# Block products of a feed-forward stage: spread between ordinary slots, with sums of weight blocks made by adding transfers

### Which function is being tuned?

```python
def first_block(x, ...):
...
        u = rms_norm(h, mix_pre_gain[l])
        p = jnp.einsum("bsd,de->bse", u, w_in[l])
...
        mixed = jnp.concatenate([y_a, y_b], axis=-1)
        o = jnp.einsum("bse,ed->bsd", mixed, w_out[l])
        h = h + rms_norm(o, mix_post_gain[l])

        m = rms_norm(h, mlp_pre_gain[l])
        z = jnp.square(jax.nn.relu(jnp.einsum("bsd,df->bsf", m, w_up[l])))
        z = jnp.einsum("bsf,fd->bsd", z, w_down[l])
        h = h + rms_norm(z, mlp_post_gain[l])

def hybrid_layer(x, g_mix, w_in, q_gain, k_gain, w_branch, w_out, g_ffn, w_gu, w_down, rel_bias):
    B, S, _ = x.shape
    h = rmsnorm(x, g_mix)
    proj = h @ w_in
...
    x = x + merged @ w_out

    h2 = rmsnorm(x, g_ffn)
    gu = h2 @ w_gu
    x = x + (jax.nn.silu(gu[..., :D_FF_2]) * gu[..., D_FF_2:]) @ w_down
    return x
```

### What does the change do?

The seven products of a quad pair no longer stand in one run: an ordinary slot of the pair's gate columns follows each of the first six. The products are taken in another order, since the sums are now built otherwise: there are three `quad_raw` buffers, loaded as before by SyncE's queue (gate block of slot 0, up block of slot 1, gate block of slot 1), and the sums are made by four transfers a pair that GpSimd issues, each adding 512 KB of `w_gu` from memory onto a buffer. Buffer 0 takes three, one after another; buffer 1 takes one. VectorE's four sums are gone. The places of the loads, of the transposes, of the cutting in planes, of joining and rounding, and of the steps that finish gate and up move with it.

In the order of use in a pair (`feed_forward_slots`) and in the buffers:

```diff
             if quad:
-                kind += [(f, None) for f in range(QUAD)]
+                for f in range(QUAD):
+                    kind += [(f, None)] + [(None, r + f)] * (f < SPU - Q0)
             n = 2 * (SPU - Q0 if quad else SPU)
-            kind += [(None, r + i) for i in range(n)]
+            kind += [(None, r + i) for i in range(n // 2 if quad else 0, n)]
...
-        quad_raw = at("quad_raw", 156, [P, 2, 2, KS, W])
+        quad_raw = at("quad_raw", 156, [P, 3, KS, W])
```

SyncE's queue:

```diff
-                if i == 0:
-                    if quad_of(p):
-                        sp.wait_ge(lo_ready, FF_PAIR[p - 1][0] + QUAD)
-                    else:
-                        sp.wait_ge(slot_used, G_FF)
-                sp.dma_start(quad_raw[:, i // 2, i % 2], gate_up(b, j, i % 2, i // 2)
+                if quad_of(p) == 0:
+                    sp.wait_ge(slot_used, G_FF)
+                else:
+                    sp.wait_ge(lo_ready, FF_PAIR[p - 1][0] + (13, 11, 7)[i])
+                sp.dma_start(quad_raw[:, i], gate_up(b, j, int(i == 1), int(i > 0))
                              ).then_inc(quad_in[i], 16)
...
-                        if j and i == n:
+                        if j and i == (10 if quad else n):
                             turn_planes(X_FF + b * NCH + j - 1, "ff")
                         load_ff(r + i, gate_up(b, j, unit, s))
-                        if j < FF_PAIRS[b] - 1 and 4 <= i < 8:
-                            load_quad(p + 1, i - 4)
+                        if j < FF_PAIRS[b] - 1 and (i if quad else i - 4) in (7, 9, 10):
+                            load_quad(p + 1, {7: 2, 9: 1, 10: 0}[i if quad else i - 4])
```

TensorE, where `quad_pair` takes the place of `quad_slots` and `after_quad` (`other_slot` holds the 12 matmuls of an ordinary slot, as the inner loops of `after_quad` did):

```diff
+                quad_product(g, tp[:, 0, :], tile_of(0, 0))
                 pe.wait_ge(evacuated, u - 1)
...
+                other_slot(g + 1, 0, 2)
                 pe.wait_ge(evacuated, u)
...
+                quad_product(g + 2, acc[:, 1, 0, :], sum_of(3), stop=False)
+                other_slot(g + 3, 0, 3)
+                quad_product(g + 4, po[:, :], sum_of(0))
+                other_slot(g + 5, 0, 4)
+                quad_product(g + 6, acc[:, 0, 0, :], tile_of(1, 0), start=False, stop=False)
+                other_slot(g + 7, 0, 5)
+                quad_product(g + 8, tp[:, 1, :], sum_of(2))
+                other_slot(g + 9, 0, 6)
+                quad_product(g + 10, sc[:, :], sum_of(1))
+                other_slot(g + 11, 0, 7)
+                quad_product(g + 12, acc[:, 0, 1, :], tile_of(1, 1), start=False)
                 for s in range(Q0, SPU):
...
+                    other_slot(g + 13 + s - Q0, 1, s)
```

ScalarE, `use` and `ff_block`:

```diff
-                    i, need = ((0, None), (2, None), (0, 1), (1, 2), (0, 3), (2, 4), (3, None))[f]
-                    if need is None:
+                    i, added = ((0, 0), (1, 0), (0, 1), (2, 0), (0, 2), (1, 1), (0, 3))[f]
+                    if added == 0:
                         act.wait_ge(quad_in[i], 16 * (q + 1))
+                    elif i == 0:
+                        act.wait_ge(whole_sum, 16 * (3 * q + added))
                     else:
-                        act.wait_ge(quad_sum, 4 * q + need)
-                    src = quad_raw[:, i // 2, i % 2]
+                        act.wait_ge(outer_sum, 16 * (q + 1))
+                    src = quad_raw[:, i]
...
-                    uses(g + 5, g + 16)
-                    if j:
-                        join(j - 1)
-                    uses(g + 16, g + 17)
-                    if j:
-                        rounded(j - 1)
-                    uses(g + 17, g + 18)
+                    uses(g + 5, g + 18)
                     act.wait_ge(evacuated, u + 2 * j + 1)
...
                     a_.then_inc(silu_done, 1)
-                    uses(g + 18, g + 19 + RING)
+                    if j:
+                        join(j - 1)
+                    uses(g + 18, g + 19)
+                    if j:
+                        rounded(j - 1)
+                    uses(g + 19, g + 19 + RING)
```

VectorE loses `quad_add` with its four calls, and in `ff_block` (the three additions to `parts_ff` move later in the same way):

```diff
-                    uses(g + 4, g + 8)
+                    uses(g + 4, g + 5)
                     if j:
                         gated_product(j - 1)
-                    uses(g + 8, g + 9)
+                    uses(g + 5, g + 13)
                     if j:
                         part_planes("ff", zz, (z_ready, z + j))
-                    uses(g + 9, g + 11)
...
+                    uses(g + 15, g + 17)
+                    dve.wait_ge(rs_ok, 6)
                     dve.wait_ge(combined, 3 * q + 2)
+                    dve.wait_ge(slot_used, g + 13)
+                    nc.vector.tensor_tensor(ev[:, 0], acc[:, 0], parts_ff[:, 0::2], ALU.add
+                                            ).then_inc(evacuated, 1)
```

GpSimd, behind its last memset:

```diff
+            for p in range(1, len(FF_PAIR)):
+                b, j, g = p // 4, p % 4, FF_PAIR[p][0]
+                pool.wait_ge(lo_ready, g + 1)
+                pool.dma_start(quad_raw[:, 0], gate_up(b, j, 1, 0), accum_op=ALU.add
+                               ).then_inc(whole_sum, 16)
+                pool.wait_ge(lo_ready, g + 3)
+                pool.dma_start(quad_raw[:, 1], gate_up(b, j, 1, 0), accum_op=ALU.add
+                               ).then_inc(outer_sum, 16)
+                pool.wait_ge(lo_ready, g + 5)
+                pool.wait_ge(whole_sum, 16 * (3 * quad_of(p) + 1))
+                pool.dma_start(quad_raw[:, 0], gate_up(b, j, 1, 1), accum_op=ALU.add
+                               ).then_inc(whole_sum, 16)
+                pool.wait_ge(lo_ready, g + 9)
+                pool.wait_ge(whole_sum, 16 * (3 * quad_of(p) + 2))
+                pool.dma_start(quad_raw[:, 0], gate_up(b, j, 0, 1), accum_op=ALU.add
+                               ).then_inc(whole_sum, 16)
```

More of the change, by code:

```diff
@@ L279, in build_program @@
         wide_zero = sem("wide_zero")
-        quad_in = [sem(f"quad_in{i}") for i in range(4)]
-        quad_sum = sem("quad_sum")
+        quad_in = [sem(f"quad_in{i}") for i in range(3)]
+        whole_sum = sem("whole_sum")
+        outer_sum = sem("outer_sum")
         x_form = sem("x_form")
@@ L492, in _ @@
                     load_ff(r + i, w_dn2[:, b * KT + KS * s:b * KT + KS * s + KS, j * W:(j + 1) * W])
-                    if b < 2 and 20 <= i < 24:
-                        load_quad(4 * b + 4, i - 20)
+                    if b < 2 and i in (20, 23, 26):
+                        load_quad(4 * b + 4, {20: 2, 23: 1, 26: 0}[i])
             for j in range(NCH - 1):
@@ L796, in tile_of, with sum_of, other_slot, quad_pair @@
                         a_lo[:, KS * half_:KS * half_ + KS, tk * P:(tk + 1) * P])
-            def quad_slots(p, u):
+            def sum_of(n):
+                return x_hi[:, n], x_lo[:, n]
+            def other_slot(g, unit, s):
+                pe.wait_ge(lo_ready, g + 1)
+                for k in range(KS):
+                    for tk in range(TT):
+                        kt, out = KS * s + k, acc[:, unit, tk, :]
+                        xh, xl = (part[:, kt, tk * P:(tk + 1) * P] for part in (a_hi, a_lo))
+                        wh, wl = w_hi[:, g % RING, k, :], w_lo[:, g % RING, k, :]
+                        first = s == Q0 and k == 0 and (unit, tk) != (1, 0)
+                        last = s == SPU - 1 and k == KS - 1 and (unit, tk) != (0, 1)
+                        nc.tensor.matmul(out, xh, wl, start=first, stop=False)
+                        nc.tensor.matmul(out, xh, wh, start=False, stop=False)
+                        mm = nc.tensor.matmul(out, xl, wh, start=False, stop=last)
+                mm.then_inc(slot_used, 1)
+            def quad_pair(p, u):
                 g, _, _ = FF_PAIR[p]
@@ L812, in quad_slots @@
-                quad_product(g, 5, acc[:, 0, 1, :], *tile_of(1, 1), True)
-                pe.wait_ge(evacuated, u)
-                quad_product(g, 6, acc[:, 1, 0, :], x_hi[:, 3], x_lo[:, 3], True)
-            def after_quad(g0, unit):
-                for s in range(Q0, SPU):
[L819 to L830, removed]
-                    mm.then_inc(slot_used, 1)
+                other_slot(g + 1, 0, 2)
@@ L840, in ff_block @@
                     if quad:
[L841 to L843 removed]
+                        quad_pair(p, u + 2 * j)
                         continue
@@ L1923, in _ @@
                 part_planes("mix", h[:, :, j], (h_ready, 2 * NCH + j + 1))
-            def quad_add(q, n, to, one, other):
-                nc.vector.tensor_tensor(quad_raw[:, to // 2, to % 2], quad_raw[:, one // 2, one % 2],
-                                        quad_raw[:, other // 2, other % 2], ALU.add
-                                        ).then_inc(quad_sum, 1)
             def use(g):
                 f, r = FF_KIND[g - G_FF]
-                if f is None:
-                    src = raw[:, r % RING]
-                else:
-                    q = quad_of(max(p for p in range(len(FF_PAIR)) if FF_PAIR[p][0] <= g))
-                    i = (0, 2, 0, 1, 0, 2, 3)[f]
-                    src = quad_raw[:, i // 2, i % 2]
-                    if f == 4:
```

(14 more changed lines are left out.)

51 lines of the change are left out of this document (18 added, 33 removed).

### What did one profiled run look like?

One profiled execution on the slowest core, in us unless ns is written; L12 is line 12 of the kernel. 1 busy time (PEld: TensorE's weight loads), 2 busy tenths in 40 slices (PEclk: granted clock), 3 DMA queues, 4 the chain that ended last, 5 costly groups with the idle time before them and its releaser, 6 DMA issues.

```text
span 2485.6 us, 28783 instructions
## 1 busy us (share of the span) xinstructions
PE 2466.3 (99%) x10957; PEld 2038.9 (82%) x10957; DVE 1608.4 (65%) x1743; ACT 1409.5 (57%) x1716; POOL 67.0 (3%) x78
## 2 busy tenths in 40 slices
PE   9999999999999999999999999999999999999999
PEld 8888888888888888888888888888787888788887
DVE  5988576556555565666577645556587567866774
ACT  6886566455455465556666644546555445554453
POOL 0110000000000000011100000000000000000000
PEclk9999999999999999999999999999999999999999
DMA  8997668677677676577766666667757765575755
GB/s 287 262 268 205 203 191 223 208 215 226 195 210 209 192 218 196 161 222 213 218 185 206 193 196 202 203 187 221 223 167 212 232 198 185 172 222 183 237 176 169
DMA packets 348554, 515.34 MB, mean 207 GB/s; under 512 B 113840, under 2 KB 114152, under 8 KB 348168
## 3 DMA queue, kind: packets, MB, share of 16 engines
q1 hardware_dynamic: 343592, 496.63, 66.1%
q0 software_dynamic: 4688, 16.93, 3.0%
q10 hardware_dynamic: 144, 0.01, 0.0%
HBM read 476.52 MB, written 4.47 MB: 194 GB/s over the span
## 4 chain that ended last, share of the span: by engine, by line
PE 89%; DVE 6%; DMA 2%; ACT 2%; issue 1%; SPq 1%; POOL 0%; DVEq 0%; ACTq 0%; POOLq 0%
PE acc L531 26%; PE acc L533 26%; PE acc L532 26%; DVE w_lo L1945 3%; PE acc L829 3%; PE acc L828 3%; PE acc L827 3%; DMA raw<-w_gu_dram 1%; DVE quad_raw L1928 1%; ACT w_hi L1282 1%; DMA planesT_mix<-planes_mix 0%; ACT joined_ff L917 0%; SPq L366 0%; DVE ev L2027 0%; PE tp L567 0%
## 5 line engine op out<-in xcount | busy, mean ns | idle before, releaser
L1371 DVE TENSOR_TENSOR w_lo<-raw,w_hi 128x1024 fp32r<-128x1024 f32 x628 | 761.2, 1224 | 539.6 <-ACT w_hi L880 539.0
L880 ACT ACTIVATE w_hi<-raw 128x1024 fp32r<-128x1024 f32 x628 | 659.3, 1059 | 639.1 <-PE acc L533 628.4
L531 PE MATMUL acc<-w_lo,a_hi 128*128 128x512 f32 x1664 | 652.2, 392 | 4.0 <-DVE a_lo L1420 3.2
L533 PE MATMUL acc<-w_hi,a_lo 128*128 128x512 f32 x1664 | 648.7, 390 | 0.0
L532 PE MATMUL acc<-w_hi,a_hi 128*128 128x512 f32 x1664 | 648.5, 390 | 0.0
L531 PE MATMUL acc<-w_lo,b_hi 128*128 128x512 f32 x1104 | 430.0, 389 | 0.3 <-DVE w_lo L1371 0.3
L532 PE MATMUL acc<-w_hi,b_hi 128*128 128x512 f32 x1104 | 429.5, 389 | 0.0
L533 PE MATMUL acc<-w_hi,b_lo 128*128 128x512 f32 x1104 | 429.5, 389 | 0.0
L1945 DVE TENSOR_TENSOR w_lo<-raw,w_hi 128x1024 fp32r<-128x1024 f32 x220 | 267.3, 1223 | 184.2 <-ACT w_hi L1282 183.3
L1282 ACT ACTIVATE w_hi<-raw 128x1024 fp32r<-128x1024 f32 x220 | 232.0, 1059 | 250.4 <-PE acc L533 111.8
L531 PEld LDWEIGHTS acc<-w_lo,a_hi 128*128 128x128 f32 x1664 | 313.1, 188 | 69.4 <-DVE a_lo L1420 3.7
(11 more groups left out here) (259 smaller groups left out, 1900.8 us busy)
## 6 DMA issues: line engine op xcount, KB each, us to landing
raw<-w_in_dram SPq DMA_DIRECT2D x272, 512.0 KB, 4.5
raw<-w_down_dram SPq DMA_DIRECT2D x216, 512.0 KB, 4.2
raw<-w_gu_dram SPq DMA_DIRECT2D x136, 512.0 KB, 4.6
raw<-w_up_dram SPq DMA_DIRECT2D x128, 512.0 KB, 3.8
raw<-w_out_dram SPq DMA_DIRECT2D x64, 512.0 KB, 4.2
quad_raw<-w_gu_dram SPq DMA_DIRECT2D x40, 512.0 KB, 5.8
raw<-w_branch_dram SPq DMA_DIRECT2D x32, 512.0 KB, 4.2
tap_sum<-tap_add POOLq DMA_DIRECT2D x20, 512.0 KB, 7.1
```

The source lines that it names most:

```text
L531: nc.tensor.matmul(out, xh, wl, start=s == 0 and k == 0, stop=False)
L533: mm = nc.tensor.matmul(out, xl, wh, start=False, stop=s == n - 1 and k == KS - 1)
L880: nc.scalar.activation(w_hi[:, ring], raw[:, ring], ACT.Copy).then_inc(hi_ready, 1)
L1371: nc.vector.tensor_tensor(w_lo[:, ring], raw[:, ring], w_hi[:, ring].bitcast(F32), ALU.subtract).then_inc(lo_ready, 1)
```

### How fast was the old version?

| what | value |
|---|---|
| runs | 2485.97, 2487.53, 2489.61 us |
| profiled execution | 2487.44 us |
| its span | 2485.6 us |
| granted TensorE clock in it | 0.999 |
| TensorE busy | 99% of the span, 10957 matmuls |
| VectorE, ScalarE, GpSimd busy | 65%, 57%, 3% |
| mean of the 16 DMA engines | 207 GB/s |
| quad pairs and the two `w_down` parts between them | 1807.05 to 2416.06 us of the span |

### What was expected?

TensorE, busy in 99% of the span, was taken to bound the kernel. New stalls of 34.6 us less 13.3 us of old ones gave +21.3 us on 2487.4: 2508.7 us, own range 2492 to 2540, 8 in 10 2477 to 2546.

### What happened to the run time?

The edit cost 0.57% of the run time.

The changed kernel took **2499.86 us** (median of five runs, 2499.14 to 2506.11), the kernel before 2487.53 us: a ratio of 1.0057, 95% interval 1.0043 to 1.0072. It is slower by 12.3 us; 2508.7 us were forecast. The profiled execution took 2502.98 us, with a span of 2501.2 us: 15.6 us more than before.

A forecast was written before the change was run, and what follows sets the result against it.

The forecast's parts named there:

- The ceiling: Ten quad pairs: TensorE loses 13.3 us to old stalls, all that the change can win, giving 2474.1 us.
- The landing: GpSimd's adds from memory onto a buffer: each lands 7.1 us after its issue starts, taken from on-chip adds.
- The chain of turns: Buffer 0's rounding, remainder and add, three times a pair: 9.8 us a turn, 29.3 us in all, late without a lead.
- The last slot: End of a pair with planes: TensorE waits 1.2 us in pairs 1, 5, 9 and 2.0 in 2, 3, 6, 7, 10.
- signs of being wrong: Adds landing under 6.2 us, transposes no longer holding up the load behind them, or TensorE waiting at other places.
- settled pairs: Pairs 2, 3, 6, 7, 10, with planes and no lead: a cycle of 48.35 us against 42.16, stalling 6.2 us each.
- the transposes and the wake: SyncE's queue behind the cut in planes: 4.94 us until the next load, part of the path to the last slot.
- pairs with full lead: Pairs whose first remainder is ready 5.57 us ahead: 4 and 8 stall nothing; 1, 5, 9, with planes, 1.2 us each.
- contention: Rival: adds lengthened by small pieces, other loads and buffer 1's overlapping add land in 8.7 us, 2555 us; chance 0.14.
- The other edits at nothing: Adds' issues on GpSimd, VectorE's additions to `parts_ff` and the finishing of gate, moved by whole slots: no cost.
- The page's rule: GpSimd-issued transfers: 2.0 us plus bytes at 436 GB/s, 3.2 us for 512 KB; if it held, the change wins 13.3 us.
- early landing: Rival: adds land in 5.5 us or less, the chain keeps its lead and transposes fit, 2475 us; chance 0.20.

The follow-up runs named there:

- e3: Changed kernel with GpSimd's four adding transfers a pair as plain copies, sums left out of what is computed: 2468.12 us, ratio 0.9921.
- e4: Changed kernel with each adding transfer cut to 256 KB, the other half of each sum left out: 2468.22 us, ratio 0.9921.
- e9: Changed kernel's spread order with VectorE's four sums in place of adds, planes cut earlier, third sum one slot later: 2468.3 us, ratio 0.9921.
- e1: Kernel before, with pair 0's four quad loads issued behind ordinary loads 11 to 14 in place of 4 to 7: 2482.54 us, ratio 0.9979.
- e6: Changed kernel without the add onto buffer 1, its sum left out, buffer 0's chain whole: 2489.45 us, ratio 1.0009.
- e5: Changed kernel with planes cut behind the fifth product's remainder in place of the seventh's, transposes two loads earlier: 2496.5 us, ratio 1.0035.
- e8: Changed kernel run again with no edit, for its spread: 2500.32 us, ratio 1.0052.

### Why was the prediction right, and where it was not?

- **The ceiling, 13.3 us of old stalls: right.** Three kernels (e3, e4, e9) have none of them, at 2468.1 to 2468.3 us. The forecast's floor of 2474.1 was 5.8 us too high, 5.5 of which e1 shows.
- **The landing, 7.1 us: right in size.** The adds have a median of 7.5 us. The second ones have 5.9, under the 6.3 that was held to be the least, but the first and third make up for it: pair 6 has 7.7, 5.7 and 9.1, 22.5 us where 21.3 were forecast. The load on the engines was 3.2 us each, not "at most 2.8"; a pair's transfers were put at 39 us, and pair 6 has a share of 0.80 over 47.69 us, 38.2. The taken value came from adds between on-chip buffers, so in this case these rows carried over to adds from memory.
- **The chain of turns: the mechanism right.** ScalarE's largest wait is for the adds, TensorE waits for the last sum in nine pairs, the planes are cut 28.15 us into pair 6 (24 to 29 were named), and its cycle is 47.6 us against 48.35.
- **The last slot, 13.6 of the 34.6 us: wrong.** TensorE was to wait there 1.2 us in three pairs and 2.0 in five. It never did. Of the signs of being wrong that the prediction named, waits at other places did come up, and the transposes held up the load behind them only 2.7 us.
- **Term that was left out: VectorE's own work behind the last sum.** The cut in planes was moved to just ahead of the remainder that TensorE wants next, and priced only for the transposes behind it. It makes 10.3 us of stalls (9.8 in e6), and e5, which moves it, leaves 1.2 us. In settled pairs they are a part of what the cycle costs anyway. In pairs 1, 5 and 9 they come on top, 1.4 us each: close to the 1.2 forecast there, by another engine at another slot, which is luck.
- **Term that was mis-sized: the transposes and the wake, 4.94 us.** Measured 2.66 in pair 6 and 2.66 in e6 (2135.15 to 2137.81). The row of before is from a place where quad loads surround them, and the change moves these away; that this is the cause is shown for pair 0 (e1) and likely for the others. With 2.66 and the prediction's own steps the last slot is never late, the settled pairs stall 3.9 us each and the pairs with full lead not at all: 19.6 us in place of 34.6. e6, which has that chain without buffer 1's add, lost 17.6 in the settled pairs.
- **Term that was left out: buffer 1's add beside the chain.** The sum gave it nothing, it stood only under contention. e6 is 13.3 us of stalls lower (34.6 less 21.3; 12.1 against e8's 33.4), 10.9 us by the medians. Some 9 of the 13.3 are waits, in the pairs with full lead, and it is why pair 4 stalls; some 4 are the lower clock.
- **Term that was left out: the granted clock.** About 4 us in the profiled execution, in pairs 2 and 6. e8 has one such stretch, e6 none.
- **Luck.** A tail priced too high and three terms left out nearly cancelled. The profiled execution also lay 3.1 us above the median of the runs, so the median holds about 31.5 us of stalls (2499.86 less the 2468.3 of e9), and the match of 34.6 to the tenth is luck.
- **Edit that was costed at nothing: pair 0's quad loads behind its second transposes.** Worth 5.5 us (e1), which is the difference between +21.3 and the +15.6 of the span. The prediction looked at the queues of the ten pairs and not at that of the plain one.
- **The other edits at nothing** show no wait of TensorE in e9, which has the spread order, an earlier cut and VectorE's sums.
- **The page's rule** fell, for adds and for copies. A plain copy of 512 KB by GpSimd landed in a median of 4.3 us (e3), an add in 7.5. By the Trainium skill, "DMA: Bandwidth & Descriptors", section "Anatomy of one DMA — SWDGE (gpsimd) path", an estimate for 512 KB is 3.2 us, and the section gives no price for adding.
- **The rivals.** What early landing would bring was sized well: with landings of 4 to 5 us every stall goes (e3, e4), 2468 us, its 2475 less the 5.7 of pair 0. It failed on its condition alone. Contention was half true: not all adds at 8.7 us, but some at 9.0 to 9.2. The forecast's median ran 8.8 us above the result: 5.7 are pair 0, 3.1 are that the profiled execution, whose stalls met the 34.6, lay above its median.

### What carries over to other kernels?

An adding transfer takes work from an idle-looking engine and puts it on a chain: each sum then costs a landing, not an instruction, so it pays only where the buffer isn't needed again for longer than a landing under the stage's own load. Here 1.22 us of VectorE in a gap was the cheaper place: with the spread order and VectorE's sums, each in a slot of its own and the planes cut earlier (e9), the whole loss was won. Before pricing a moved load, look at what it stood ahead of in its queue, in the first and last turns of the loop too. Work that is moved on an engine also needs a price for what it now stands ahead of there, not only for what follows from it. And when a sum comes out right, check its terms by pair and by place: this one did so by errors of opposite sign.

### What did the runs show of the hardware?

- An add of 512 KB from memory onto a buffer held all 16 DMA engines 3.2 us and landed in 5.6 to 9.2 us (up to 9.7 in e8, and once 10.0 beside transposes in e5); a plain copy 1.7 us and 3.9 to 5.2; an add of 256 KB 1.8 us and 4.1 to 5.7. GpSimd's issue took 1203, 724 and 865 ns.
- Two DMA transposes held SyncE's queue 8.28 us behind a run of quad and ordinary loads, and 2.6 us with fewer loads ahead.
- Waits of like length don't cost alike. In pair 4 TensorE waited 2.61 us for the last sum, and the granted clock stayed at 1.00 (2053 to 2057 us). In e8, the same kernel, it waited 2.63 us at the same place, and the clock was 0.57 in those 4 us. In pair 2 a wait of 1.80 us was enough: the clock was 0.54 from 1873 to 1880 us. In pair 6 it had waited 0.60 us at 2125.75, then nothing until 2.72 us ahead of 2143.74, and went on with starts 0.43 us apart in place of 0.2267, the lower of the two levels, 1.2 GHz, for six matmuls. The window 2144 to 2150 us has a clock of 0.78: 1.2 us more on top of the wait. Why one wait brought it and another not, the traces don't settle.
